# Reordering the low-rank jobs and the interleaved gate pieces of the RWKV feature stage

### What is the reference?

```python
def rwkv_features(z, v_first, mu, w0, w2, a0, a2, k_k, k_a, g2, vres):
    z = token_shift(z, mu)
    r, k, v, wd, ad, gd = jnp.split(z, RWKV_SPLITS, axis=-1)
    wd = wd.reshape(B, T, N_DIR, 64)                 # N_DIR = 2
    ad = ad.reshape(B, T, N_DIR, 64)
    w = -softplus(-(w0 + einsum('btdl,dlc->btdc', tanh(wd), w2))) - 0.5
    decay = exp(-exp(w))
    a = sigmoid(a0 + einsum('btdl,dlc->btdc', ad, a2))
    kk = (k * k_k) / max(sqrt(sum over the head of its square), 1e-12)
    k_dir = k[:, :, None, :] * (1 + (a - 1) * k_a)
    if vres is None: v_first = v
    else: v = v + (v_first - v) * sigmoid(v0 + (v @ v1) @ v2)
    g = sigmoid(gd) @ g2
# later, in the merge: sigmoid(gate_cols) with gate_cols = h @ w_in[:, gate columns] (3 x 1024 wide)
```

### What was edited?

The `w` and `a` jobs are listed with d outside and the channel tile inside, instead of d inside. The gate pieces stand behind nearly every job instead of in bunches: in layer 0 one behind each of jobs 2 to 13 and two behind each of jobs 14 to 19 (24 in all, as before), in layer 1 two behind each of jobs 2 to 21 (40 in all, as before). The third and fourth key sums stand at jobs 10 and 11 instead of 10 and 12. Every job from the fourth on waits for its own PSUM bank to be read, where before a `w` or `a` pair waited once, at d = 0, for both banks.

```diff
--- before.py
+++ after.py
@@ -1239,7 +1239,7 @@
     def first(t):
         return CTX if late and (t == GD_T or R_T <= t < R_T + KC) else 0
 
-    jobs = [(kind, d, c) for kind in "wa" for c in range(KC) for d in range(2)]
+    jobs = [("w", d, c) for d in range(2) for c in range(KC)] + [("a", d, c) for d in range(2) for c in range(KC)]
     if l:
         jobs += [("v1", None, 0)] + [("v2", None, c) for c in range(KC)]
     V2 = len(jobs) - KC
@@ -1266,7 +1266,9 @@
 
         def pieces(n):
 
-            return ({3: 7, 7: 7, 11: 7, 15: 7, 16: 4, 20: 8} if l else {3: 6, 7: 6, 11: 6, 15: 6}).get(n, 0)
+            if l:
+                return 2 if 2 <= n < 22 else 0
+            return 0 if n < 2 else 1 if n < 14 else 2
 
         def last_job(v):
 
@@ -1454,12 +1456,10 @@
                     if n == 8:
                         key_sum(0)
                         key_sum(1)
-                    if n in (10, 12):
-                        key_sum(n // 2 - 3)
-                    if n >= 4 and kind not in "wa":
+                    if n in (10, 11):
+                        key_sum(n - 8)
+                    if n >= 4:
                         pe.wait_ge(lora_out.sem, lora_out.at(n - 3))
-                    elif n >= 4 and d == 0:
-                        pe.wait_ge(lora_out.sem, lora_out.at(n - 2))
                     o = ps[:, n % 4]
                     if kind in "wa":
                         src, wt = (pr[:, WD_T], w2) if kind == "w" else (pr[:, AD_T], a2)
```

### What does the profiler show before the change?

How to read it: one execution, slowest core, us unless ns; L and a number is a source line. 1 busy time by engine, 2 the same in 40 slices (tenths; PEclk the granted TensorE clock), 3 DMA queues, 4 the chain that set the end, 5 groups by cost and what they waited for, 6 DMA issues and landing times. The chain is left out here.

```text
span 2757.2 us, 53919 instructions
## 1 busy us (share of the span) xinstructions
PE 2400.8 (87%) x22284; PEld 1558.4 (57%) x22284; DVE 1230.6 (45%) x2684; ACT 788.2 (29%) x1898; POOL 403.6 (15%) x418
## 2 busy tenths in 40 slices
PE   6999989878879997999899599999868878797975
PEld 3444455467744444566566555557557767564643
DVE  4877764688842114542222610024668842521213
ACT  2110165455531002132222110034445540221211
POOL 0000000222340001132222000000213330222220
PEclk9999999989999997999999899999979999899998
DMA  8554301200025102699986822222300033598995
GB/s 359 224 234 183 153 3 54 90 14 5 5 79 212 69 0 81 270 400 352 354 328 243 335 99 92 92 77 88 105 16 4 4 102 142 236 399 327 395 354 200
DMA packets 80579, 466.97 MB, mean 169 GB/s; under 512 B 19408, under 2 KB 31312, under 8 KB 51920
## 3 DMA queue, kind: packets, MB, share of 16 engines
q1 hardware_dynamic: 53584, 413.14, 38.2%
q0 software_dynamic: 26752, 50.39, 4.9%
HBM read 444.31 MB, written 65.27 MB: 185 GB/s over the span
## 5 line engine op out<-in xcount | busy, mean ns | idle before, releaser
L523 PE MATMUL win_ps<-h,win_ring 128*128 128x512 f32 (+1 forms) x1024 | 396.8, 549 | 10.1 <-PEq L293 5.4
L2439 PE MATMUL xp_psG<-moe_ring,rt_xt 128*64 128x256 f32 (+1 forms) x2048 | 344.9, 389 | 1.2 <-DMA moe_ring<-in_moe 0.9
L523 PEld LDWEIGHTS win_ps<-h,win_ring 128*128 128x128 f32 x1024 | 195.6, 192 | 202.1 <-issue 195.4
L2439 PEld LDWEIGHTS xp_psG<-moe_ring,rt_xt 128*64 128x64 f32 (+1 forms) x2048 | 251.5, 164 | 69.4 <-issue 11.7
L583 DVE SCALAR_TENSOR_TENSOR mod_acc<-ada_ring,cv_silu,mod_acc 128x512 f32<-128x512 f32 x280 | 198.0, 748 | 10.8 <-issue 0.4
L2460 PE MATMUL xp_psY<-moe_ring,rt_aT 128*64 128x512 f32 (+1 forms) x512 | 179.2, 607 | 14.9 <-DVE rt_aT L2712 14.9
L2320 POOL DMA_INDIRECT y_rows<-rt_y,rt_dst x92 | 92.3, 1004 | 488.8 <-DVE rt_y L2717 247.4
L2705 DVE TENSOR_TENSOR rt_sg<-rt_sg,xp_psG 128x128 f32<-128x128 f32 x92 | 26.4, 287 | 278.8 <-ACT rt_sg L2511 278.8
L2424 PEld LDWEIGHTS xp_psT<-cst,rt_xg 128*128 128x128 f32 x736 | 85.8, 145 | 113.1 <-DMA rt_xg<-h_rows,rt_tok 75.8
L2424 PE MATMUL xp_psT<-cst,rt_xg 128*128 128x128 f32 x736 | 103.0, 285 | 50.7 <-DMA rt_xg<-h_rows,rt_tok 50.7
L2717 DVE COPY rt_y<-xp_psY 128x512 f32<-128x512 f32 x92 | 63.6, 691 | 182.1 <-DMA y_rows<-rt_y,rt_dst 117.2
(11 more groups left out here) (467 smaller groups left out, 4250.9 us busy)
## 6 DMA issues: line engine op xcount, KB each, us to landing
moe_ring<-in_moe SPq DMA_DIRECT2D x128, 1536.0 KB, 13.4
ada_ring<-in_ada SPq DMA_DIRECT2D x22, 2048.0 KB, 14.8
win_ring<-in_win SPq DMA_DIRECT2D x20, 2048.0 KB, 7.7
cb_yg<-y_rows SPq DMA_DIRECT2D x16, 1024.0 KB, 12.4
mg_ring<-in_mg SPq DMA_DIRECT2D x16, 768.0 KB, 4.4
mg_wo<-in_wo SPq DMA_DIRECT2D x2, 4096.0 KB, 13.6
pr<-y_rows SPq DMA_DIRECT2D x8, 1024.0 KB, 18.6
ml_gate_ring<-in_mg SPq DMA_DIRECT2D x12, 512.0 KB, 3.6
```

The source lines that it names most:

```text
L523: last = pe.matmul(ps[:, n % NB, first(n):T], ring[:, j % 2, c, m * P:(m + 1) * P], h[:, c, first(n):T], start=c == 0, stop=c == KD - 1)
L2439: last = pe.matmul(psG[at:at + m, u % 2, 0:2 * P].rearrange("p (q n) -> p q n", q=2), xt[:, u % 2, c, at:at + m], ring[:, slot, c:2 * KD:K ...
```

### How fast was the old version?

| | before |
|---|---|
| median of 3 runs | 2760.31 us (2759.01 to 2761.07) |
| the profiled execution's own time | 2759.01 us |
| its span in the trace | 2757.2 us, 53919 instructions |
| mean granted TensorE clock | 0.945 |
| PE busy | 2400.8 us (87%) |
| DVE busy | 1230.6 us (45%) |
| ACT busy | 788.2 us (29%) |
| POOL busy | 403.6 us (15%) |
| 64-row jobs, `rf_ps<-pr,rf_lw` at L1467 | 64 passes in both layers, 522.0 to 1991.1 us |
| gate pieces, `rf_psG<-h,rf_gate_ring` at L248 | 176 passes |

### Faster or slower?

Change in run time: +1.1%.

The changed kernel takes 2790.26 us (median of 4 runs, 2787.13 to 2798.47) against 2760.69 us before (median of 4 runs too): ratio 1.0112, 95% interval 1.0089 to 1.0136, so it is slower by 25 to 38 us. The profiled executions differ by 29.0 us.

The account below looks back on a forecast made before the run. TensorE was taken to set the pace in each layer's feature stage. The terms summed as 13.3 + 1.6 + 1.6 + 1.9 - 0.7 = 17.7 us slower, giving 2778.0 us, range 2771.5 to 2783.5.

Parts of the forecast that it names:

- lost overlap, both layers: Feature stages: all 16 jobs of a layer lose their overlap, 6.6 us a layer, 13.3 us for both.
- switches between heights: Feature stages: some twenty more switches between jobs and gate pieces a layer, at 0.04 us each, add 1.6 us.
- later last gate in layer 0: Layer 0's end: last gate behind last g job, scan some 5.2 us after TensorE instead of 3.6, 1.6 us more.
- four more pieces ahead of the last v2 job: Layer 1: four more pieces before the last v2 job, which starts ScalarE's final chain, add 4 x 0.47 = 1.9 us.
- shorter wait on the first gate's copy: Layer 1: most of the 1.38 us wait on the first gate's copy is given back, say 0.7 us.
- The rival named in the prediction: Feature stages: one-direction jobs hide behind gate pieces, removed waits pay for the tail; time stays at 2760 (same 0.04).

### Why the prediction named the right direction and the wrong size

**The main cause.** The kernel became slower because TensorE, which runs almost without a hole in the feature stage of each layer, lost the overlap of the two directions (rows 0 to 63 and 64 to 127 of the array at once) in all 16 low-rank jobs of a layer, and because it now changes far more often between 64-row jobs and 128-row gate pieces, which costs 0.20 us each time. The first is worth 13.7 us over both layers and the second 8.4 us. From the first job to the start of the scan the stage grew from 40.01 to 52.34 us in layer 0 and from 44.45 to 56.84 us in layer 1, 24.7 us together.

| term | forecast, us | shown, us |
|---|---|---|
| lost overlap, both layers | 13.3 | 13.7 (16 pairs x 0.86) |
| switches between heights | 1.6 | 8.4 (18 and 24 more, x 0.20) |
| later last gate in layer 0 | 1.6 | 2.0 |
| four more pieces ahead of the last v2 job | 1.9 | 1.7 (4 x 0.43) |
| shorter wait on the first gate's copy | -0.7 | -0.9 (1.38 to 0.52) |
| sum | 17.7 | 24.9, where the stages show 24.7 |

**Lost overlap: right.** The forecast was that neighbours of one direction, or neighbours with a piece between them, no longer run together, at 6.6 us a layer. (It also said that all neighbours then have the same direction. Three neighbouring pairs of a layer don't, but pieces stand between them, so nothing changes.) With the new job order alone layer 0 took 46.84 us, 6.83 us more than before. With the old order and the spread pieces it took 51.49 us, only 0.85 us less than with the whole change. So each of the two edits destroys the overlap by itself (the spread pieces all but one pair of it), and the two losses don't add up: what counts is whether two jobs of different rows stand directly behind each other.

**Switches: the step that failed.** The forecast had counted the additional changes of pass height about right, some twenty a layer (18 and 24 in fact), but priced one at 0.04 us, an estimate without a row of its own. It is 0.20 us: when the jobs were given 128 rows, with order, banks and waits unchanged, a job or a piece took 0.86 us instead of 1.06 us, and the 27 switches of layer 0 gave back 5.39 us. This one term was 6.8 us too small, of the 7.2 us by which the whole sum fell short of the terms shown. With the terms shown the forecast time would have been 2785.2 us, above the forecast range (to 2783.5 us) already. Four jobs in a row had been read as 1.99 us. From their start to the start of the pieces they take 1.92 us: 2 x 0.86 = 1.71 us for two pairs and 0.2 us for one switch, so the price was hidden in that number. It was also open in the timeline of weight loads before the change: the loader's usual idle of 0.24 us became 0.76 us at each change of height, and the load started together with its matmul instead of a pass ahead. The Trainium skill, page "TensorEngine Tiling (Array Packing)", section "Key Properties", has a rule that bears on this: "Mode switching requires drain: Changing tiling mode (not just tile) drains the TensorE". The traces agree with it as far as they go: they show the late load and the 0.20 us, not the draining itself.

**The tail of layer 0: right in kind, 0.4 us short.** The forecast was that the last gate moves behind the last job, that ScalarE copies it before the exponentials of the key norm, and that the scan then starts some 5.2 us after TensorE's end. In the kernel after, ScalarE stood 7.54 us in that wait and the scan began 5.59 us after TensorE's end instead of 3.61 us. The forecast had put 1.1 us between the end of the exponentials and the scan. The kernel before already shows 1.61 us there: they end at 558.24 + 2.19 = 560.43 us, and the scan starts at 562.04 us. That accounts for the missing 0.4 us. In all three variants that keep the last gate behind the last job (old job order, jobs of 128 rows, pieces between whole pairs) the scan starts 5.59 us after TensorE, and with the pieces put back 3.61 us.

**The wait and the extra pieces in layer 1: right.** The forecast gave back 0.7 us of a wait and added 1.9 us for four pieces. The wait for the first gate's copy fell from 1.38 to 0.52 us. The four pieces that moved ahead of the last value-residual job (v2) are worth 4 x 0.43 = 1.7 us; no run tried them alone, but with this term the sum closes on the stages.

**The rival named in the prediction**, that single-direction jobs hide behind the pieces beside them, is refuted by the same steps: a job between two pieces takes 1.06 us, as long as a whole pair between its pieces, so nothing of it is hidden.

**What the stages don't hold.** The timed difference is 25 to 38 us, and the stages' 24.7 us are 0.90%, at its lower edge. In the profiled executions the rest lies in code that the change doesn't touch: 6.1 us before the first job of layer 0, minus 2.7 us between the stages, plus 0.9 us behind them. Such stretches differ from one execution to the next: over the six kernels profiled (before, after and four variants), all with the same code there, the one between the stages took 1403.9 to 1415.8 us and the one behind them 743.3 to 749.3 us. The start of the first job was 522.0 us before, 528.1 us after, 523.6 us with the job order alone, 523.3 us with all but the job order, 523.6 us with jobs of 128 rows and 531.6 us with the pieces between whole pairs. It doesn't follow the order or the spread of the jobs. The granted clock differed there: 0.90 over the first 50 us in the kernels that started that job at 522.0 to 523.6 us, 0.80 in the two that started it at 528.1 and 531.6 us; from 300 to 500 us it was 0.94 against 0.92 and 0.91. Why a given execution gets the one or the other was not settled. The stages alone fit the timed runs: in all five changed kernels the growth of the two stages lies inside the interval of the timed ratio (with the old order and the spread pieces 23.9 us, 0.87%, against 0.72 to 1.14%).

### What carries over to other kernels?

Before small products are spread between large ones on TensorE, count two things in the new order: how many pairs on disjoint rows still stand directly behind each other, and how many times the pass height changes. Here a pair parted cost 0.86 us and a change of height 0.20 us, whatever stood between; keeping the pairs whole brought the added stage time from 24.7 down to 6.5 us. The weight loader's idle time in the trace shows where the switches are (0.76 us instead of 0.24 us here); their price is read from the starts of the passes. Then check that the last interleaved piece doesn't hold back an in-order engine whose next work is on the path.

### What did the runs show of the hardware that was not expected?

- A change between 64-row and 128-row passes costs 0.20 us at a granted clock of 1.0 (27 switches, 5.39 us), and 32-row jobs between pieces show the same 1.06 us. It shows as about 0.10 us in the stretch before the change and 0.10 us in the one behind it: two gate pieces of layer 1 (256 columns each) take 0.86 us between 128-row jobs, 0.97 us between a 32-row and a 128-row job (2032.40 to 2033.37 us after the change), and 1.06 us between two 64-row or 32-row jobs. Between passes of 128 rows, even with other banks, other moving operands and other weight tiles, it costs nothing: jobs and pieces of 128 rows alternate at 0.86 us each.
- Two 64-row jobs on disjoint rows overlap fully: their four passes take 1.06 us between pieces, and so do the two passes of a lone job. Both times hold the price of one change of height.
- The first value-residual job of layer 1 (v1) has 128 rows, but weight tiles of 32 columns. It pays too, so the width of the tile counts as well as its height. With jobs of 128 rows the two pieces ahead of v1 take 0.96 us (2003.65 to 2004.61 us) instead of 0.86 us, and the two between v1 and the first 32-row v2 job take 1.06 us (2008.16 to 2009.22 us), with a change on both sides.
